# Interleaving the odd layer's attention with its projections and its output projection

## The chip, the cores and the metric

The kernel runs on one core of a Trainium2 chip. The metric is the device time of one execution in microseconds (us). All times of instructions come from one profiled execution of the kernel before.

## The reference, cut to what matters

The reference is a model of eight sublayers over one sequence of 256 tokens with 1024 features, all in float32. Six of them come first (feed-forward blocks, a hybrid mixer and a latent attention), then an even and an odd attention layer. The change is in the last of them, the odd layer. For a normed input `u` it computes

- 16 projections of `u` (1024 features in): queries, keys, values and gates of a causal attention with 8 heads of 64 (`cq`, `ck`, `cv`, `cz`), and of a second attention with 8 query heads (`dq`), whose keys and values come in three kinds: selected, window and compressed (`kv`), with gate rows `dz` and branch gates `dg`
- a norm for each head on queries and keys: `x * rsqrt(mean(x * x) + 1e-6) * gain`
- compressed keys and values: 15 blocks of 32 tokens through a two-layer network, `silu(x @ w1) @ w2`
- softmax attention with a distance penalty for each pair of heads; for the second attention the three branches are weighted by `sigmoid(dg)` and summed
- the products of the attention outputs with `silu(cz)` and `silu(dz)`, and `x = x + out @ w_out`.

## The kernel before, in words

TensorE multiplies in pairs of halves: each float32 weight and source is split into a high part (a rounding, on ScalarE, `split_hi`) and a low part (a subtraction, on VectorE, `split_lo`), and a product is three matmuls (`product`, line 837). Weights come through a ring of seven 1 MB slots, filled by DMAs that SyncE issues in the order in which tiles were made; a slot is free again when its `split_lo` is done.

The odd layer is three stages, with all engines drained between them.

1. `projections` (line 1078): 16 jobs, each 256 output columns, 8 steps over the input features (`kt`), 48 matmuls. A job's result stays in one of four banks until ScalarE takes it (`take`). ScalarE in turn `j` splits the weights of job `j + 2`, runs the hook `act_mid[j]` and takes job `j`; VectorE subtracts and runs the hooks `post`, three jobs behind. Seven of the jobs are followed by the head norm (`HeadNorms`): a matmul that sums squares (`sums`, line 2744), a logarithm and an exponential on ScalarE (`rstd`), and the multiplication on VectorE (`apply`, lines 3022 to 3033). The network for compressed keys and values is spread over hooks (`hidden`, `silu_h`, `second`, `take_kv`, `key_sums`, `key_norm`). The four gate jobs end in ScalarE's Silu, straight from the bank (line 2982).
2. `attention` (line 1360): 16 `Pair`s of heads, each with two query halves, so 32 units. A unit is: logits on TensorE (line 1392), penalty and row maximum on VectorE (line 1499), exponential on ScalarE (line 1457), division by the row sum on VectorE (lines 1509 to 1525), transposes on TensorE (line 1405), a copy on ScalarE (line 1472), and for every second unit the product with the values (line 1420). Logits, transposes and outputs alternate between two sets of banks. Step `i` issues the logits of unit `i`, the transposes of `i - 2`, and the value product of `i - 3`.
3. `out_proj` (line 1305): the attention output in `uT` is split, and four jobs of 24 matmuls of 512 columns follow. The last additions (line 3224) and the output DMAs end the kernel.

Of the kernel before, what the change touches and what calls it, by code (L numbers as in the profile page):

```python
# [128 lines left out]
def two_blocks_kernel(nc, D, out, stop=99):  # L129
    with ExitStack() as ctx:  # L130
# [277 lines left out]
        class Opening:  # L408
# [71 lines left out]
            def pe(self, pe):  # L480
                pass
# [864 lines left out]
        class Pair:  # L1346


            def __init__(self, heads, bias, out, times=None, weight=None, causal=True, keys=SEQ, first=True, last=True,
                         joint=False):  # L1350
                self.heads, self.bias, self.out, self.times, self.weight = heads, bias, out, times, weight
                self.causal, self.keys, self.first, self.last, self.joint = causal, keys, first, last, joint

# [1360 lines left out]

        class HeadNorms:


            def __init__(self):
# [19 lines left out]
            def sums(self, pe, j):  # L2738
# [3 lines left out]
                if i >= 2:  # L2742
                    pe.wait_ge(head_rstd.sem, head_rstd.base + i - 1)
                nc.tensor.matmul(PB[4 + i % 2][:, :], table("blocks"), self.sq[:, i % 2, :], start=True, stop=True) \  # L2744
                    .then_inc(head_sums.sem, head_sums.up())

            def rstd(self, act, j):
# [6 lines left out]
                nc.scalar.activation(r, PB[4 + i % 2][:, :], ACT.Ln, bias=eps[:, 1:2], scale=1.0 / 64) \  # L2754
# [24 lines left out]
        def even_layer(head):  # L2779
# [6 lines left out]
            norms = HeadNorms()  # L2786
# [164 lines left out]
        def odd_layer(head):  # L2951
# [17 lines left out]
            norms = HeadNorms()  # L2969
# [15 lines left out]
            jobs, post, pe_pre, act_post, act_mid, phi = [], {}, {}, {}, {}, []  # L2985
# [9 lines left out]
            tile, k, k0, fill, _ = proj_T(w, o_kv, 2 * P, ksw)  # L2995
            jobs.append((tile, k, k0, fill, take_cmp))

# [6 lines left out]
            def add_pe(dve):  # L3004
                gains(dve)
# [10 lines left out]

            post[0] = add_pe
# [20 lines left out]
            def phi_tiles(c):  # L3038
# [3 lines left out]
                return cols_tile(w, c, 2 * P)  # L3042

            for n, (c0, dst) in enumerate(((o_cq, cqT), (o_ck, ckT), (o_dq, dqT), (None, None))):
                for t in range(1 if dst is None else 2):
                    j = len(jobs)
                    x = ksw if dst is None else dst[:, 2 * t:2 * t + 2, :]
                    if dst is None:
                        make = lambda: halves_tile(o_kv + 256, o_kv + 512)
                    elif j == 5:  # L3050
                        make = lambda c=c0 + 256 * t: phi_tiles(c)
                    else:
                        make = lambda c=c0 + 256 * t: cols_tile(w, c, 2 * P)
                    jobs.append(norms.job(j, make, x))
                    pe_pre[j + 2] = lambda pe, j=j: norms.sums(pe, j)
                    act_mid[j + 2] = lambda act, j=j: norms.rstd(act, j)
                    post[j] = lambda dve, j=j, n=n, t=t, x=x: apply(dve, j, n, t, x)
# [3 lines left out]

            jobs.append((lambda: cols_tile(w, o_dg, 24), KT, 0, gate_fill,
                         lambda copy, bank: copy(dgT[0:24, :], bank[0:24, 0:SEQ])))
            jobs += [proj_tok(w, o_cv + 256 * t, 256, cv[:, :, 256 * t:256 * t + 256]) for t in range(2)]
            jobs.append((lambda: halves_tile(o_kv + 384, o_kv + 640), KT, 0, fill_tok(256, KT),
                         lambda copy, bank: copy(vsw, bank[:, :].rearrange("p (a t) -> p a t", a=TT))))
            for c0, dst in ((o_cz, czT), (o_dz, dzT)):
                jobs += [silu_T(c0 + 256 * t, dst[:, 2 * t:2 * t + 2, :]) for t in range(2)]
            j_gate = 8

            def hidden(pe):
                norms_before(pe)
                pe.wait_ge(cmp_source.sem, cmp_source.base + 1)
                for i in range(2):
# [3 lines left out]
                    for l in range(16):  # L3078
                        last = nc.tensor.matmul(PB[6 + i][:, 0:2 * N_CMP], wv[:, l, :], XB[i][:, l, 0:2 * N_CMP],  # L3079
                                                start=l == 0, stop=l == 15)  # L3080
# [3 lines left out]
            norms_before = pe_pre[5]  # L3084
            pe_pre[5] = hidden

            def silu_h(act):
                for i in range(2):
                    act.wait_ge(phi_used.sem, phi_used.base + i + 1)
                    nc.scalar.activation(h1[i][:, 0:2 * N_CMP], PB[6 + i][:, 0:2 * N_CMP], ACT.Silu) \  # L3090
                        .then_inc(cmp_hidden[i].sem, cmp_hidden[i].up())
                log_exp_tables()

            act_post[5] = silu_h

            def second(pe):
                sums_before(pe)
                pe.wait_ge(cmp_hidden[0].sem, cmp_hidden[0].base + 1)
                nc.tensor.matmul(PB[6][:, 64:64 + 2 * N_CMP], phi_w2[:, 0:2, :].rearrange("p i n -> p (i n)"),
                                 h1[0][:, 0:2 * N_CMP], start=True, stop=True).then_inc(cmp_out[0].sem, cmp_out[0].up())  # L3100
                pe.wait_ge(cmp_hidden[1].sem, cmp_hidden[1].base + 1)
                for g in range(2):
                    last = nc.tensor.matmul(PB[7][0:N_CMP, 64 + 64 * g:128 + 64 * g],
# [3 lines left out]
            sums_before = pe_pre[7]  # L3107
            pe_pre[7] = second

            def take_kv(act):  # L3110
                act.wait_ge(cmp_out[0].sem, cmp_out[0].base + 1)
                k = PB[6][:, 64:64 + 2 * N_CMP]
                nc.scalar.copy(kcT[:, :, 0:N_CMP], k.rearrange("p (g n) -> p g n", g=2))
                nc.scalar.activation(kc_sq, k, ACT.Square).then_inc(cmp_hidden[0].sem, cmp_hidden[0].up())
                act.wait_ge(cmp_out[1].sem, cmp_out[1].base + 1)
                nc.scalar.copy(vc[0:N_CMP, :, :].rearrange("p g d -> p (g d)"), PB[7][0:N_CMP, 64:192]) \
                    .then_inc(cmp_hidden[1].sem, cmp_hidden[1].up())

            act_post[7] = take_kv

            def key_sums(pe):
                last_sums(pe)
# [160 lines left out]
```

## Time and profile before

| what | value |
| --- | --- |
| median of 3 runs | 1590.43 us (1585.94 to 1590.82) |
| span of the profiled execution | 1601.1 us; no separate time is given for it |
| TensorE busy | 1480.9 us, 92% of the span |
| VectorE busy | 1149.2 us, 72% |
| ScalarE busy | 868.2 us, 54% |
| granted TensorE clock, mean of the span | 0.949 |
| odd layer's projections, attention, output (us from the span's start) | 1382.3 to 1491.4, 1491.4 to 1571.2, 1571.2 to 1601.1 |

Busy time counts an engine's work and not its waits; a granted clock of 1.00 is 2.4 GHz and 0.50 is 1.2 GHz, and a value between them is a mean over a stretch that had both.

### The profile page before, as it was taken

The page shows a single profiled execution, that of the slowest core. Times are in us where ns is not written, and L with a number is a line of the kernel's source. Part 1 is how long each engine was busy: PE and PEld are TensorE (multiplying, and loading weights), DVE is VectorE, ACT ScalarE, POOL GpSimd, SP SyncE. Part 2 cuts the span into 40 slices and gives each one's busy share as a digit, 9 for nine tenths or more (in the row PEclk, how much of TensorE's full clock was granted, in tenths as well). Part 3 has the DMA queues.
Part 4 walks back from the last instruction along what each step waited for, and adds up shares of the span by engine and source line. Part 5 has one row for each costly group of instructions (what it writes and reads, how often), then busy time and mean ns, then how long its engine had stood idle before and what let it go on. Part 6 is the DMA issues. An engine that isn't in the chain of part 4 may idle for free. (4 is left out here: it accounts for less than half of the span.)

```text
span 1601.1 us, 23384 instructions
## 1 busy us (share of the span) xinstructions
PE 1480.9 (92%) x8807; PEld 1264.3 (79%) x8807; DVE 1149.2 (72%) x2059; ACT 868.2 (54%) x1615; POOL 0.2 (0%) x4
## 2 busy tenths in 40 slices
PE   3999999997989999999998998899989997999898
PEld 3888879997778888888886876788878985899645
DVE  6888878968589887898888567875575537525454
ACT  1554545644565545655445565655548937565453
POOL 0000000000000000000000000000000000000000
PEclk9999999999999999999999999999998988989657
DMA  9999768530049887498883253675555432553000
GB/s 370 345 318 338 271 225 266 181 106 1 1 149 328 296 304 262 137 328 311 290 310 124 65 183 116 223 234 203 184 184 172 145 119 93 147 163 127 1 1 27
DMA packets 197382, 306.14 MB, mean 191 GB/s; under 512 B 10552, under 2 KB 158999, under 8 KB 197271
## 3 DMA queue, kind: packets, MB, share of 16 engines
q1 hardware_dynamic: 196464, 304.40, 56.0%
q8 instruction: 70, 1.15, 0.3%
q10 hardware_dynamic: 806, 0.26, 0.1%
q14 instruction: 42, 0.34, 0.1%
HBM read 303.59 MB, written 1.05 MB: 190 GB/s over the span
## 5 line engine op out<-in xcount | busy, mean ns | idle before, releaser
L915 PE MATMUL bank<-u_hi_lo,w_hi 128*128 128x512 f32 x1344 | 472.6, 396 | 9.9 <-DVE arena L981 9.9
L914 PE MATMUL bank<-u_hi_lo,w_lo 128*128 128x256 f32 x1176 | 327.9, 279 | 0.0
L970 DVE TENSOR_TENSOR w_lo<-weight_ring,w_hi 128x1024 fp32r<-128x1024 f32 x264 | 308.0, 1220 | 17.4 <-ACT w_hi L940 16.7
L915 PEld LDWEIGHTS bank<-u_hi_lo,w_hi 128*128 128x128 f32 x1344 | 246.1, 188 | 62.2 <-DVE arena L981 13.9
L940 ACT CAST w_hi<-weight_ring 128x1024 fp32r<-128x1024 f32 x264 | 260.7, 1047 | 41.0 <-DMA weight_ring<-in_ffn_w_gate_dram 27.0
L914 PEld LDWEIGHTS bank<-u_hi_lo,w_lo 128*128 128x128 f32 x1176 | 221.7, 189 | 7.3
L1161 DVE TENSOR_TENSOR wp_lo<-weight_ring,wp_hi 128x1024 fp32r<-128x1024 f32 (+4 forms) x149 | 167.4, 1163 | 41.8 <-ACT wp_hi L1128 41.3
L837 PE MATMUL bank<-src_hi,wp_hi 128*128 128x256 f32 (+2 forms) x672 | 191.1, 298 | 2.1 <-ACT src_hi L434 1.7
L837 PE MATMUL bank<-src_hi,wp_lo 128*128 128x256 f32 (+2 forms) x672 | 180.9, 284 | 0.0
L837 PE MATMUL bank<-src_lo,wp_hi 128*128 128x256 f32 (+2 forms) x672 | 180.8, 284 | 0.0
L1128 ACT CAST wp_hi<-weight_ring 128x1024 fp32r<-128x1024 f32 (+4 forms) x149 | 143.4, 1007 | 40.2 <-PE bank L837 38.1
L353 DVE SCALAR_TENSOR_TENSOR zT<-weight_ring,silu_c,zT 128x1024 f32<-128x1024 f32 x126 | 161.6, 1282 | 4.7 <-DMA weight_ring<-in_mod_w_dram 2.0
L837 PE MATMUL bank<-w_hi,hidden_hi 128*128 128x512 f32 x352 | 140.6, 400 | 0.0
L837 PE MATMUL bank<-w_hi,hidden_lo 128*128 128x512 f32 x352 | 137.1, 389 | 0.0
L837 PE MATMUL bank<-w_lo,hidden_hi 128*128 128x512 f32 x352 | 137.0, 389 | 0.0
L837 PEld LDWEIGHTS bank<-src_hi,wp_hi 128*128 128x128 f32 (+2 forms) x672 | 126.2, 194 | 8.7 <-issue 6.7
L837 PE MATMUL bank<-wp_hi,src_hi 128*128 128x256 f32 (+2 forms) x356 | 117.6, 349 | 14.6 <-ACT wp_hi L1128 14.6
L837 PEld LDWEIGHTS bank<-src_lo,wp_hi 128*128 128x128 f32 (+2 forms) x672 | 124.4, 191 | 3.5 <-issue 3.2
L837 PEld LDWEIGHTS bank<-src_hi,wp_lo 128*128 128x128 f32 (+2 forms) x672 | 124.3, 191 | 0.3
L952 ACT COPY arena<-bank 128x256 f32<-128x256 f32 x88 | 33.0, 375 | 168.2 <-PE bank L915 168.2
L837 PE MATMUL bank<-wp_lo,src_hi 128*128 128x256 f32 (+2 forms) x356 | 111.9, 331 | 0.0
L837 PE MATMUL bank<-wp_hi,src_lo 128*128 128x256 f32 (+2 forms) x356 | 109.6, 323 | 0.0
(358 smaller groups left out, 2200.7 us busy)
## 6 DMA issues: line engine op xcount, KB each, us to landing
weight_ring<-in_mod_w_dram SPq DMA_DIRECT2D x72, 1024.0 KB, 6.8
weight_ring<-in_ffn_w_gate_dram SPq DMA_DIRECT2D x44, 1024.0 KB, 5.9
weight_ring<-in_ffn_w_up_dram SPq DMA_DIRECT2D x44, 1024.0 KB, 5.5
weight_ring<-in_ffn_w_down_dram SPq DMA_DIRECT2D x44, 1024.0 KB, 8.2
weight_ring<-in_hyb_w_in_dram SPq DMA_DIRECT2D x16, 1024.0 KB, 8.3
weight_ring<-in_w_in_e_dram SPq DMA_DIRECT2D x16, 1024.0 KB, 6.4
weight_ring<-in_w_in_o_dram SPq DMA_DIRECT2D x13, 1024.0 KB, 6.1
weight_ring<-in_hyb_w_out_dram SPq DMA_DIRECT2D x4, 1024.0 KB, 5.0
```

The source lines that it names most:

```text
L353: ins = nc.vector.scalar_tensor_tensor(out=acc, in0=tile.w[:, k, :], scalar=c, in1=acc, op0=ALU.mult, op1=ALU.add)
L837: last = nc.tensor.matmul(out, lhs[l], rhs[r], start=start and i == 0, stop=stop and i == len(terms) - 1, skip_group_check=group)
L914: nc.tensor.matmul(bank[:, 0:SEQ], w[1], u[:, 0:SEQ], start=False, stop=False, skip_group_check=True)
L915: last = nc.tensor.matmul(bank[:, :], w[0], u, start=kt == 0, stop=kt == KT - 1, skip_group_check=True)
L940: nc.scalar.copy(part_view(wh, n, part), raw).then_inc(w_hi.sem, w_hi.up())
L952: nc.scalar.copy(part_lo[:, 1, :], gate_up_bank(j, 1)[:, SEQ:2 * SEQ]).then_inc(up_half.sem, up_half.up())
L970: nc.vector.tensor_tensor(part_view(wl, n, part), raw, part_view(wh, n, part).bitcast(F32), ALU.subtract).then_inc(w_lo.sem, w_lo.up())
L1128: nc.scalar.copy(view(wh, n, ka, kb, tile), tile.w[:, ka:kb, :]).then_inc(w_hi.sem, w_hi.up())
L1161: nc.vector.tensor_tensor(view(wl, n, ka, kb, tile), tile.w[:, ka:kb, :], view(wh, n, ka, kb, tile).bitcast(F32), ALU.subtract) \
```

## The change

One new stage `merged` takes the place of the odd layer's three. The 16 projection jobs come in another order: the second attention's inputs first. From job 6 on, TensorE runs steps of the attention between the `kt` steps of a job: two in jobs 6 and 7, three in jobs 8 to 15 (before `kt` 0, 3 and 6), and eight more in the four output jobs (16 to 19). VectorE and ScalarE run the same steps at the end of their turn for that job, behind the splits of the next job's weights and behind the hooks. Banks are shared out anew: logits have one set (banks 0 and 1) and transposes one (bank 6), norm sums one (bank 2), the small products one (bank 3); projection results have two in place of four, and weight pieces four slots in place of six. Gate rows are no longer ScalarE's Silu: ScalarE writes `exp(-z)` and a copy of `z`, and VectorE computes `z / (1 + exp(-z))` with a reciprocal (`Gates`). The attention outputs are split for the output projection (`mix_hi`, `mix_lo`) as each quarter is done.

```diff
+        class Steps:
+            def pe(self, pe, i):
+                if i < len(units):
+                    if i >= 1:
+                        pe.wait_ge(biased.sem, biased.base + 2 * i)
...
+                    for hh in range(2):
+                        q, k, _, _ = pairs[n].heads[hh]
+                        last = nc.tensor.matmul(PB[hh][:, 0:w], q[:, a * P:(a + 1) * P], k[:, 0:w], start=True, stop=True)
...
+                if 2 <= i < len(units) + 2:
+                    u = i - 2
+                    pe.wait_ge(rows_ready.sem, rows_ready.base + u + 1)
+                    if u >= 1:
+                        pe.wait_ge(probsT_copied.sem, probsT_copied.base + u)
...
+        def merged(jobs, steps, ticks, w_out, order, mix_at, mix_in, head, at_pe, at_act, at_dve):
+            n_proj, slots, piece = len(jobs), 4, KT * P
...
+            @block.scalar
+            def _(act):
...
+                def split_hi(j):
+                    for n, ka, kb, tile in pieces[j]:
+                        act.wait_ge(loaded[tile.slot], tile.need)
+                        if n >= slots:
+                            act.wait_ge(w_used.sem, w_used.base + n - slots + 1)
+                        nc.scalar.copy(view(wh, n, ka, kb, tile), tile.w[:, ka:kb, :]).then_inc(w_hi.sem, w_hi.up())
...
+                head.act(act, split_hi, sh)
+                log_exp_tables()
+                split_hi(1)
+                for j in range(1, n_jobs + 1):
+                    if j + 1 < n_jobs:
+                        split_hi(j + 1)
+                    if j - 1 < n_proj:
+                        act.wait_ge(w_used.sem, w_used.base + pieces[j - 1][-1][0] + 1)
+                        jobs[j - 1][4](nc.scalar.copy, PB[4 + (j - 1) % 2]).then_inc(job_taken.sem, job_taken.up())
+                    for run in at_act.get(j, ()):
+                        run(act)
+                    for i in sorted(tick_no.get(j, {}).values()):
+                        steps.act(act, i)
+                    if j in mix_of:
+                        m = mix_of[j]
+                        act.wait_ge(*mix_in(m))
...
+                        nc.scalar.copy(mixed(m)[0], mixed_src(m)).then_inc(mix_hi.sem, mix_hi.up())
...
+            def _(dve):
...
+                for j in range(n_jobs):
+                    if j + 1 < n_jobs:
+                        split_lo(j + 1)
+                    for run in at_dve.get(j, ()):
+                        run(dve)
+                    for i in sorted(tick_no.get(j, {}).values()):
+                        steps.dve(dve, i)
...
+            def _(pe):
...
+                for j in range(1, n_proj):
+                    for run in at_pe.get(j, ()):
+                        run(pe)
+                    if j >= 2:
+                        pe.wait_ge(job_taken.sem, job_taken.base + j - 1)
+                    fill = jobs[j][3]
+                    for n, ka, kb, tile in pieces[j]:
+                        pe.wait_ge(w_lo.sem, w_lo.base + n + 1)
+                        w = (view(wh, n, ka, kb, tile), view(wl, n, ka, kb, tile))
+                        for kt in range(ka, kb):
+                            if kt in tick_no.get(j, {}):
+                                steps.pe(pe, tick_no[j][kt])
+                            last = fill(PB[4 + j % 2], (w[0][:, kt - ka, :], w[1][:, kt - ka, :]), kt,
+                                        (sh[:, kt, :], sl[:, kt, :]))
+                        last.then_inc(w_used.sem, w_used.up())
...
+        class Gates:
...
+                def take(copy, bank):
+                    nc.scalar.activation(self.e, bank[:, :], ACT.Exp, scale=-1.0).then_inc(z_exp.sem, z_exp.up())
+                    return copy(z, bank[:, :])
...
+            def finish(self, dve, j, z):
+                dve.wait_ge(z_exp.sem, z_exp.base + self.of_job[j] + 1)
+                dve.wait_ge(job_taken.sem, job_taken.base + j + 1)
...
+                nc.vector.tensor_scalar(self.e, self.e, 1.0, 1e30, ALU.add, ALU.min).then_inc(vstep.sem, vstep.up())
+                dve.wait_ge(vstep.sem, vstep.count)
+                nc.vector.reciprocal(self.e, self.e).then_inc(vstep.sem, vstep.up())
+                dve.wait_ge(vstep.sem, vstep.count)
+                nc.vector.tensor_tensor(z, z, self.e, ALU.mult).then_inc(z_done.sem, z_done.up())
...
-            norms = HeadNorms()
+            norms = HeadNorms((2,))
...
-            def silu_T(c0, dst):
-                tile, k, k0, fill, _ = proj_T(w, c0, 2 * P, dst)
-                return tile, k, k0, fill, lambda copy, bank: nc.scalar.activation(
-                    dst.rearrange("p a t -> p (a t)"), bank[:, :], ACT.Silu)
...
+            def head_job(n, t):
...
+                at(at_pe, j + 2, lambda pe: norms.sums(pe, j))
+                at(at_act, j + 2, lambda act: norms.rstd(act, j))
+                at(at_dve, j + 3, lambda dve: apply(dve, j, n, t, x))
+
+            def gate_rows_job(c0, dst, t):
...
+                at(at_act, j, lambda act: z_rows.before(act, j))
+                at(at_dve, j + 1, lambda dve: z_rows.finish(dve, j, z))
...
+            head_job(2, 0)
+            head_job(3, 0)
             jobs.append((lambda: cols_tile(w, o_dg, 24), KT, 0, gate_fill,
...
+            head_job(2, 1)
+            gate_rows_job(o_dz, dzT, 0)
+            head_job(0, 0)
+            head_job(1, 0)
+            head_job(0, 1)
+            gate_rows_job(o_dz + 256, dzT[:, 2:4, :], 0)
+            head_job(1, 1)
+            jobs += [proj_tok(w, o_cv + 256 * t, 256, cv[:, :, 256 * t:256 * t + 256]) for t in range(2)]
+            gate_rows_job(o_cz, czT, 0)
+            gate_rows_job(o_cz + 256, czT[:, 2:4, :], 0)
...
+            at(at_pe, 3, hidden)
+            at(at_act, 3, hidden_exp)
+            at(at_dve, 3, hidden_silu)
+            at(at_pe, 5, second)
+            at(at_pe, 5, turn_gates)
...
+            at(at_dve, 6, gates)
+            at(at_dve, 7, key_norm)
...
-            attention(pairs)
-            out_proj(D["w_out_o_2"][0], uT, 0)
+            steps = Steps(pairs)
+            ticks = {6: (0, 4), 7: (0, 4), **{j: (0, 3, 6) for j in range(8, 16)}, 16: (0, 2, 3), 17: (0, 2, 3), 18: (0, 2)}
+            merged(jobs, steps, ticks, D["w_out_o_2"][0], (2, 3, 0, 1), (12, 15, 17, 18),
+                   lambda m: (out_taken.sem, out_taken.base + 2 * m + 2), head, at_pe, at_act, at_dve)
```

So the jobs of the kernel after are: 0 the source of the compressed keys and values, 1 `dq`, 2 the selected and window keys, 3 `dg`, 4 the selected and window values, 5 `dq`, 6 `dz`, 7 `cq`, 8 `ck`, 9 `cq`, 10 `dz`, 11 `ck`, 12 and 13 `cv`, 14 and 15 `cz`, 16 to 19 the output.

## Rows read from the trace of the kernel before

**Rows 1.** Windows by stage: length, busy us (instructions) of engines, granted clock, DMA share, GB/s

```profile
1382.30:1491.40 109.10, 109.10 (x833) 104.82 (x832) 47.57 (x70) 64.27 (x94) 0.00 (x0) 0.95 0.45 137
1491.40:1571.20 79.80, 69.66 (x329) 37.71 (x328) 41.62 (x232) 40.90 (x162) 0.00 (x0) 0.58 0.00 1
1571.20:1601.10 29.90, 24.69 (x96) 19.87 (x96) 14.42 (x16) 9.86 (x12) 0.00 (x0) 0.88 0.09 35
```

**Rows 2.** Chain of work that ended last, odd layer: start us, us, what

```profile
1382.33 18.10 PE bank L837 x144
...
1432.12 0.86 PE bank L2744 x2
1432.98 5.74 PE bank L837 x48
...
1446.84 2.76 PE bank L837 x24
...
1572.88 24.71 PE bank L837 x96
```

**Rows 3.** Waits in the attention stage: us in total, times, longest us

```profile
DVE arena L1499 <- PE bank L1392: 44.0, 20, 15.0
ACT arena L1457 <- PE bank L1405: 30.6, 16, 2.8
```

**Rows 4.** Windows of 3 us, columns as in rows 1

```profile
1337.00:1340.00 3.00, 2.19 (x15) 1.45 (x14) 2.83 (x16) 2.69 (x12) 0.00 (x0) 1.00 0.00 0
1499.00:1502.00 3.00, 2.69 (x16) 1.37 (x16) 1.20 (x7) 2.26 (x10) 0.00 (x0) 0.50 0.00 0
1574.00:1577.00 3.00, 3.00 (x9) 2.33 (x8) 3.00 (x6) 3.00 (x5) 0.00 (x0) 0.50 0.00 0
1577.00:1580.00 3.00, 3.00 (x12) 2.36 (x11) 3.00 (x3) 2.08 (x3) 0.00 (x0) 0.74 0.00 0
1580.00:1583.00 3.00, 3.00 (x15) 2.49 (x14) 3.00 (x4) 2.00 (x2) 0.00 (x0) 1.00 0.00 0
```

**Rows 5.** Groups of the odd layer by line and form: count, busy us, mean ns

```profile
L1161 DVE TENSOR_TENSOR wp_lo<-weight_ring,wp_hi 128x1024 fp32r<-128x1024 f32 x38 | 44.5, 1219 | 12.0 <-ACT wp_hi L1128 12.0
...
L1128 ACT CAST wp_hi<-weight_ring 128x1024 fp32r<-128x1024 f32 x38 | 37.7, 1052 | 1.4 <-PE bank L837 1.4
...
L3028 DVE SCALAR_TENSOR_TENSOR arena<-arena,param_cols,gate_rows 64x256 f32<-64x256 f32 x8 | 3.8, 481 | 0.3 <-ACT gate_rows L2757 0.2
L3033 DVE SCALAR_TENSOR_TENSOR arena<-arena,gate_rows 128x256 f32<-128x256 f32 x8 | 3.5, 481 | 19.8 <-ACT gate_rows L2757 19.8
```

**Rows 6.** TensorE timeline in the even layer's attention: start us, us, operation

```profile
1331.68 0.88 PE L1420 MATMUL bank<-arena 128*64 128x256 f32 x8
1332.48 0.70 PE L1392 MATMUL bank<-arena 64*128 64x256 f32 x4
1333.12 0.44 PE L1405 MATMUL bank<-tables_sb,arena 128*128 128x128 f32 x2
1333.49 0.49 PE L1392 MATMUL bank<-arena 64*128 64x128 f32 x4
```

**Rows 7.** VectorE timeline of two units in the odd layer's attention

```profile
1513.85 0.43 DVE L1499 CUSTOM_DVE_ANT_0 arena<-bank,tables_sb 128x256 f32<-128x256 f32 x1 [2.39 <-PE bank L1392]
...
1515.26 0.42 DVE L1443 TENSOR_TENSOR uT<-bank,arena 128x256 f32<-128x256 f32 x1
...
1516.25 0.73 DVE L1525 TENSOR_SCALAR arena<-arena 128x256 f32<-128x256 f32 x2
```

**Rows 8.** VectorE groups of the whole span by form

```profile
L1509 DVE RECIPROCAL arena<-arena 128x2 f32<-128x2 f32 x64 | 10.3, 161 | 2.0 <-ACT arena L1457 1.5
...
L756 DVE TENSOR_SCALAR zT<-x_tok,norm_cols 128x512 f32<-128x512 f32 x4 | 1.8, 483 | 0.1
...
L2401 DVE TENSOR_TENSOR arena<-arena 128x512 f32<-128x512 f32 x2 | 1.4, 693 | 0.1
...
L3168 DVE RECIPROCAL arena<-arena 128x48 f32<-128x48 f32 x1 | 0.5, 453 | 0.0
...
L1758 DVE RECIPROCAL arena<-arena 128x8 f32<-128x8 f32 x1 | 0.2, 196 | 0.0
```

More of the change, by code:

```diff
@@ L3041, in phi_tiles @@
                     phi.append(Tile([(lambda ap: ap.rearrange("p (l n) -> p l n", l=16), src)]))
[L3042 to L3057, printed above, removed]
+                return make()
@@ new lines, in head_job @@
+            def head_job(n, t):
+                j = len(jobs)
+                if n == 3:
+                    x, make = ksw, lambda: with_phi(lambda: halves_tile(o_kv + 256, o_kv + 512))
+                else:
+                    c0, dst = ((o_cq, cqT), (o_ck, ckT), (o_dq, dqT))[n]
+                    x, make = dst[:, 2 * t:2 * t + 2, :], lambda: cols_tile(w, c0 + 256 * t, 2 * P)
+                jobs.append(norms.job(j, make, x))
+                at(at_pe, j + 2, lambda pe: norms.sums(pe, j))
+                at(at_act, j + 2, lambda act: norms.rstd(act, j))
+                at(at_dve, j + 3, lambda dve: apply(dve, j, n, t, x))
@@ L3062, in odd_layer @@
+            at(at_dve, 2, add_pe)
+            tile, k, k0, fill, _ = proj_T(w, o_kv, 2 * P, ksw)
+            jobs.append((tile, k, k0, fill, take_cmp))
+            head_job(2, 0)
+            head_job(3, 0)
             jobs.append((lambda: cols_tile(w, o_dg, 24), KT, 0, gate_fill,
                          lambda copy, bank: copy(dgT[0:24, :], bank[0:24, 0:SEQ])))
-            jobs += [proj_tok(w, o_cv + 256 * t, 256, cv[:, :, 256 * t:256 * t + 256]) for t in range(2)]
             jobs.append((lambda: halves_tile(o_kv + 384, o_kv + 640), KT, 0, fill_tok(256, KT),
@@ L3091, in silu_h, with hidden_silu @@
                         .then_inc(cmp_hidden[i].sem, cmp_hidden[i].up())
-                log_exp_tables()
-            act_post[5] = silu_h
+            def hidden_silu(dve):
+                for i in range(2):
+                    dve.wait_ge(cmp_hidden[i].sem, cmp_hidden[i].base + 1)
+                for i in range(2):
+                    h = h1[i][:, 0:2 * N_CMP]
+                    nc.vector.tensor_scalar(h, h, 1.0, 1e30, ALU.add, ALU.min).then_inc(vstep.sem, vstep.up())
+                    dve.wait_ge(vstep.sem, vstep.count)
+                    nc.vector.reciprocal(h, h).then_inc(vstep.sem, vstep.up())
+                    dve.wait_ge(vstep.sem, vstep.count)
+                    nc.vector.tensor_tensor(h, h, small[:, 32 * i:32 * i + 2 * N_CMP], ALU.mult) \
+                        .then_inc(cmp_hidden[i].sem, cmp_hidden[i].up())
@@ L3171, in gates @@
                     first = dg[:, a, :].rearrange("p (h c) -> p h c", c=3)[:, :, 0:1]
-                    nc.vector.tensor_scalar(first, first, table("cmp_seen")[:, a:a + 1], None, ALU.mult)
-            post[12] = gates
-            act_post[15] = lambda act: log_exp_tables()
-            projections(jobs, uT, post=post, act_post=act_post, pe_pre=pe_pre, act_mid=act_mid, head=head)
-            norms.close()
-            for sig in (cmp_source, *cmp_hidden, *cmp_out, phi_used, gate_step):
-                sig.close()
+                    ins = nc.vector.tensor_scalar(first, first, table("cmp_seen")[:, a:a + 1], None, ALU.mult)
+                ins.then_inc(vstep.sem, vstep.up())
+                dve.wait_ge(vstep.sem, vstep.count)
+            at(at_pe, 3, hidden)
[3 more added lines that the diff above has]
+            at(at_pe, 5, turn_gates)
+            at(at_act, 5, take_kv)
+            at(at_act, 5, exp_gates)
+            at(at_pe, 6, key_sums)
+            at(at_dve, 6, gates)
+            at(at_act, 6, key_rstd)
+            at(at_dve, 7, key_norm)
             heads = [(head_of(cqT, h), head_of(ckT, h), lambda st, h=h: cv[:, st, h * 64:(h + 1) * 64], slopes8[h])
@@ L3188, in odd_layer @@
                           lambda st, h=h: vc[0:N_CMP, h // 4, :], slopes8[h]) for h in range(8)]
-            pairs = [Pair(heads[2 * p:2 * p + 2], same_bias(causal), uT[:, p, :], times=czT[:, p, :]) for p in range(4)]
+            applied = lambda n: (head_applied.sem, head_applied.base + n)
+            taken = lambda j: (job_taken.sem, job_taken.base + j + 1)
+            pairs = []
             for p in range(4):
```

364 lines of the change are left out of this document (313 added, 51 removed).

## The prediction

> **What bounds the kernel now.** I read the windows by stage first, because the change touches only the last 219 us. In the projections TensorE is busy in all of 109.1 us at a granted clock of 0.95; in the attention it is busy in 69.7 of 79.8 us, but at 0.58; the output stage has 0.88 [rows 1]. So TensorE sets the length of each of the three stages, and in the attention it does so at the lower of its two levels. The waits of that stage say the same: VectorE's first operation of a unit waits 44.0 us in all for the logits (15.0 of them once, at the stage's start), ScalarE 30.6 us for the transposes [rows 3]. The chain of work gives TensorE's prices at full clock: a projection job 5.74 us, a norm sum 0.86, the job for `dg` 2.76, and 24.71 for the 96 output matmuls [rows 2]. The windows of 3 us give the clock's behaviour: in the odd attention 0.50 with 2.69 of 3 us busy, in a stretch of the even attention 1.00 with only 2.19 busy, and the output stage begins at 0.50 and is back at 1.00 by 1580 [rows 4]. The mean of 0.74 in the window from 1577 means that the lower level lasted until about 1578.6, that is 5.7 us of dense matmuls, which cost 2.8 us more than at full clock [rows 2, 4].
>
> I count from the first projection matmul, 1382.3, to the last output matmul, 1597.6: 215.3 us [rows 2]. The head ahead of it and the last additions and DMAs behind it stay. The weights are not the bound: DMA engines are 45% busy in the projections and idle in the attention [rows 1]; the two tiles for the compression move from job 5 to job 2 in SyncE's queue, and the tile that needs the first one's slot again is that of job 7.
>
> **TensorE's own work.** It is not removed, only moved. In the attention stage it is 69.7 us at a mean clock of 0.58, so about 40.4 us at full clock, 1.26 per unit [rows 1]. A causal pair of units at full clock reads 0.80 (values), 0.64 and 0.49 (logits), 0.37 and twice that (transposes), together 3.0 [rows 6]; units with 15 keys are cheaper, so I keep 1.26. Of it about 0.45 is logits. If TensorE never waited, the gain would be 79.8 less 40.4, and another 2 at the drained border before the output stage: some 40 us. That is one end for the sum; the rest is about what TensorE will wait for.
>
> **The wait that takes the place of the old ones.** In each job VectorE runs its units only behind the split of the next job's weights, and ScalarE can make the second half of that split only when TensorE has ended the previous job (four slots for pieces). From that end as zero: two roundings, the first of which overlaps the end of ScalarE's units by a little, until 1.9 us; the second subtraction, until about 3.3 [rows 5]; then the hook, h; then a step of the units. Two steps take 1513.85 to 1516.98, less 0.37 for the output multiplication, so 1.4 each [rows 7]. At 4.7 + h TensorE can issue the transposes of its second slot. It could have been there at 3.9 (one unit 1.26, three `kt` 2.15, logits 0.45), or 4.7 with a norm sum. Behind it come 0.8 of that unit, three `kt`, a third unit and two `kt`, 5.65 in all. **A later job thus lasts 10.4 + h**, of which TensorE works about 9.6. ScalarE isn't the bound: 64.3 us over 16 projection jobs and 40.9 over 32 units make 4.0 + 3 x 1.3 = 7.9 per job [rows 1]. VectorE's splits, 2.4, and three units, 4.1, are 6.5 without hooks. The two banks cost nothing: ScalarE takes a job some 3 us into the next one, and the bank is wanted again only at its end. ScalarE's Silus and its switches between tables go, and save nothing, for it waited on TensorE there.
>
> **The hooks.** An `apply` costs 0.9 (two of 0.48), and that of job 2 eight of 0.48, 3.9 [rows 5]. The new one is `finish`. Its reciprocal runs over 512 columns, which no row shows. Three forms lie on a line: 0.161 for 2 columns, 0.196 for 8, 0.453 for 48, so 6.4 ns a column, and 512 columns give 3.4 us [rows 8]. From below the bound is a plain operation of that size, 0.48. I take 3.4, since the three rows leave no bend. With the scalar operation, 0.5, and the multiplication, 0.7 [rows 8], `finish` is 4.6 us, four times, where ScalarE's Silu was hidden. All units of the job are queued behind it on VectorE, and TensorE waits for them. The Trainium skill ("VectorE: DVE Perf Modes", section "First, the fixed hardware budget") says that a reciprocal is an iterative division with a repeat count of 8, at the 0.96 GHz of its specifications; my estimate from that is 8 x 512 / 0.96 = 4.3 us, and by it the sum below would be 3.5 us longer. The rows' slope is flatter, and I keep it.
>
> **The sum at full clock.**
> - Jobs 0 to 5, with the compression network: before, the same stretch took 1382.33 to 1432.12, 49.8 us, with six full jobs and two norm sums after the first three jobs' one [rows 2]. Now one full job is the `dg` job (2.98 less), one sum is gone (0.86 less), and `second` and the gates' transposes, some 0.9, come in: 46.9. The chain through `hidden_silu` is hidden by the `dg` job and job 4.
> - Job 6: two units, the first behind the split and `gates`: 2.3 + 1.1 + 0.5 (row maxima), then logits 0.6 and four `kt` 2.9: 7.4.
> - Job 7: split 2.3 (ScalarE is through earlier), `finish` 4.6, `key_norm` 0.25, a step 1.4, transposes 0.6, four `kt` 2.9: 12.1.
> - Jobs 8 to 15: 8 x 10.4 = 83.2; hooks 5 x 0.9 + 2 x 4.6 = 13.7; 0.6 for a `mix_hi` ahead of a split: 97.5.
> - Jobs 16 to 19: at full clock an output matmul is (24.71 - 2.8) / 96 = 0.228 [rows 2, 4]. Job 16 has the fourth `finish`: 3.9 + 4.6 + 1.4, then 0.7, two quarters of 1.37 and the last unit's 2.4: 15.0. Job 17: four quarters 5.5 and 3.1 of units: 8.6. Job 18: values, two quarters, then 1.6 until the last quarter of the attention output is multiplied and split: 5.1. Job 19: 36 matmuls, 8.2. Together 36.9.
>
> 46.9 + 7.4 + 12.1 + 97.5 + 36.9 = 200.8, which is 14.5 less than 215.3.
>
> **The clock.** Four waits, in jobs 7, 11, 15 and 16, are 4 to 6 us long (0.8 + h less what TensorE still has). The odd attention ran at 0.50, and it took 5.7 us of dense work in the output stage until the clock was up again [rows 2, 4]. No row shows the mixture, nor a wait of this length inside a job. Per long wait the cost lies between nothing and 2.8; since ScalarE and VectorE catch up by about 1.0 while TensorE is slow, I take 1.8, in all 7. That leaves **7.3 us gained**. The profiled span is 10.7 above the median of the runs; I take the difference off the median: 1590.4 - 7.3 = 1583.
>
> **Rivals.**
> - *The clock stays low (slower).* If TensorE's mixture of dense and sparse work counts as little as the odd attention did, which stayed at 0.50 while 90% busy [rows 4], a later job needs 2 x 9.6 = 19.2 us in place of 12.2 with its hooks. Two such jobs use up the 14.5 us; all ten from job 6 on would end some 55 above before. Against it: the dense half of each job, and the even attention's 1.00 at 73% busy [rows 4]. The Trainium skill ("TensorE: Matmul & The Clock Gate", section "HAM oscillation — how this bites in real kernels") tells of a kernel in which each wait throttled the engine again, so that every stretch began at the low level. By that rule all four waits would cost the full 2.8, 4 us more than I take.
> - *The gain is larger.* If long reciprocals cost no more than other operations, 4 x 2.9 goes, and with it the long waits and the clock's fall: 14.5 + 11.7, so 1564. For it speaks only that no row has a long one; if the reciprocals stay and just the clock holds, 1576.
> - *The waits eat everything.* Step order makes TensorE wait for VectorE once more in each job, at the third slot too, if the step there takes longer than the 2.15 of three `kt`; at 1.4 and 0.9 for the exponential behind it this is near. At 0.9 more in eight jobs the 7.3 are gone: 1590.
>
> **How the numbers follow.** About 0.3%, 4.8 us, is what a measurement of this kernel can tell from no change. My forecast (four long waits, part of the clock lost, 1576 to 1590) has 0.45; of it 0.33 is below 1585.6. The larger gain has 0.20, the waits that eat all 0.13, the low clock 0.22. So faster 0.53, same 0.12 + 0.13 = 0.25, slower 0.22. The range goes from 1564, the larger gain, to 1604, where two jobs' worth of low clock beyond the 14.5 are lost; what is left out is mostly a clock that stays low throughout, and the TensorE bound below.
>
> **What would show it.** In the profile after, the reciprocal of 128x512 should read about 3.4 us, four times; TensorE's idle time should stand before the transposes of the new `pe`, with VectorE's row weights as the releaser, about 0.8 + h per job; jobs 8 to 15 should take 97 to 105 us; the granted clock should be 0.9 or so, with dips behind the four waits. If TensorE is busy without gaps at 1.00, the chain through the split was wrong and the gain nears 40; if it is busy without gaps at 0.50, the first rival holds. A DMA wait on a weight tile would be something I ruled out.

## The result and the profile after

The kernel after takes **1598.41 us** (median of 5 runs, 1596.91 to 1599.74) against 1590.41 of the kernel before in the same session (5 runs, 1584.81 to 1590.82): a ratio of 1.0057 with a 95% interval of 1.004 to 1.0074. It is slower by 8.0 us, where 7.3 us of gain were forecast.

The chain of work of the kernel after, in the odd layer, beside [rows 2] (start, us, engine, what is written, line):

```profile
1381.92 18.08 PE bank L837 x144
...
1422.84 5.96 PE bank L837 x48
...
1433.56 3.08 PE bank L837 x24
...
1439.38 3.37 DVE arena L3088
1442.77 0.70 DVE arena L3090
...
1446.42 3.79 PE bank L837 x24
1450.29 1.05 ACT wp_hi L2924
...
1551.69 1.44 PE bank L837 x12
...
1584.62 8.51 PE bank L837 x36
```

The stretch from the first to the last odd matmul is 1381.92 to 1593.13, **211.2 us**; the prediction's sum with its clock term said about 208. The borders of the prediction's groups of jobs stand in the same rows: job 5 ends at 1428.80, job 6 at 1436.64, job 7 at 1450.21, job 15 at 1553.13.

The costliest groups of the kernel after (line, engine, operation, count, busy, mean ns), beside [rows 5, 8]:

```profile
L2955 DVE TENSOR_TENSOR wp_lo<-weight_ring,wp_hi 128x1024 fp32r<-128x1024 f32 x38 | 45.8, 1224 | 25.1 <-ACT wp_hi L2924 24.9
L2924 ACT CAST wp_hi<-weight_ring 128x1024 fp32r<-128x1024 f32 x38 | 38.8, 1045 | 14.5 <-PE bank L837 14.5
L3088 DVE RECIPROCAL arena<-arena 128x512 f32<-128x512 f32 x4 | 13.4, 3353 | 0.1
```

The long reciprocal is there four times, at 3.35 us. Its waits are in the jobs that the prediction named, but one operation earlier than it said: not ahead of the transposes with the row weights as the releaser, but ahead of the logits, which wait for VectorE's penalty and row maximum (line 2830) of the unit before. This is TensorE's timeline there in jobs 7, 11, 15 and 16 (in brackets the idle time and its releaser):

```profile
1444.32 0.70 PE L2749 MATMUL bank<-arena 64*128 64x256 f32 x4 [3.18 <-DVE arena L2830]
...
1491.38 0.80 PE L2749 MATMUL bank<-arena 64*128 64x128 f32 x4 [4.41 <-DVE arena L2830]
...
1543.11 0.80 PE L2749 MATMUL bank<-arena 64*128 64x128 f32 x4 [4.61 <-DVE arena L2830]
...
1562.20 1.23 PE L2749 MATMUL bank<-arena 64*128 64x256 f32 x4 [3.81 <-DVE arena L2830]
```

Windows of the kernel after, beside [rows 4] (columns as in [rows 1]: busy time of TensorE first, granted clock third from the end):

```profile
1448.00:1460.00 12.00, 11.60 (x97) 10.01 (x97) 6.16 (x25) 6.80 (x21) 0.00 (x0) 0.98 0.25 89
1460.00:1472.00 12.00, 11.64 (x82) 8.70 (x81) 6.93 (x24) 8.04 (x22) 0.00 (x0) 1.00 0.26 87
1442.00:1448.00 6.00, 3.37 (x17) 3.03 (x18) 4.37 (x17) 2.68 (x11) 0.00 (x0) 0.75 0.27 93
1490.00:1496.00 6.00, 4.24 (x18) 2.89 (x19) 3.29 (x15) 2.48 (x10) 0.00 (x0) 0.50 0.01 4
1544.00:1550.00 6.00, 5.69 (x24) 4.50 (x24) 1.16 (x7) 1.30 (x6) 0.00 (x0) 0.50 0.01 1
1562.00:1568.00 6.00, 5.79 (x20) 3.83 (x20) 2.70 (x14) 2.70 (x10) 0.00 (x0) 0.51 0.01 3
```

The longest waits of the kernel after in the odd stretch, beside [rows 3] (engine and line that waits, what ended it, us in total, times, longest):

```profile
ACT arena L2794 <- DVE arena L2830: 35.4, 16, 5.4
DVE arena L2830 <- PE bank L2749: 34.1, 14, 6.0
ACT arena L2794 <- PE bank L2761: 28.3, 15, 5.8
```

VectorE still waits for logits and ScalarE for transposes; new is that ScalarE's exponential waits for VectorE's row maxima, up to 5.4 us, where VectorE is in a hook. Jobs 8 and 9 run at 0.98 to 1.00, so the rival of a clock that stays low is out; the clock falls to 0.50 behind each of the four long waits (0.75 is the mean of a window that had both levels). So far nearly everything stands as forecast, and yet the sign is wrong. My theory from here: the sum for the kernel after was nearly right, and what it was set against was not. The profiled execution of the kernel before was itself an untypically long one, in just the stretch that I counted from.

### The profile page after: what moved, and what is told of

It is laid out like the page before. It is cut to its first block and busy times, and to the rows that moved or that the text cites. A ratio compares the mean times of both kernels' runs of the same rounds, so it can differ in the third digit from the quotient of the medians.

```text
span 1596.6 us, 23438 instructions
## 1 busy us (share of the span) xinstructions
PE 1464.3 (92%) x8807; PEld 1256.2 (79%) x8807; DVE 1168.9 (73%) x2077; ACT 858.7 (54%) x1610; POOL 0.2 (0%) x4
## 5 line engine op out<-in xcount | busy, mean ns | idle before, releaser
L837 PE MATMUL bank<-src_hi,wp_hi 128*128 128x256 f32 (+1 forms) x672 | 193.8, 302 | 2.2 <-ACT src_hi L434 1.7
L837 PE MATMUL bank<-src_hi,wp_lo 128*128 128x256 f32 (+1 forms) x672 | 183.1, 287 | 0.0
L837 PE MATMUL bank<-src_lo,wp_hi 128*128 128x256 f32 (+1 forms) x672 | 183.0, 287 | 0.0
L1161 DVE TENSOR_TENSOR wp_lo<-weight_ring,wp_hi 128x1024 fp32r<-128x1024 f32 (+4 forms) x110 | 122.5, 1151 | 28.6 <-ACT wp_hi L1128 28.1
L837 PEld LDWEIGHTS bank<-src_hi,wp_hi 128*128 128x128 f32 (+1 forms) x672 | 127.7, 196 | 11.3 <-issue 9.0
L837 PEld LDWEIGHTS bank<-src_lo,wp_hi 128*128 128x128 f32 (+1 forms) x672 | 126.1, 193 | 2.6 <-issue 2.2
L837 PEld LDWEIGHTS bank<-src_hi,wp_lo 128*128 128x128 f32 (+1 forms) x672 | 125.9, 193 | 0.5
L1128 ACT CAST wp_hi<-weight_ring 128x1024 fp32r<-128x1024 f32 (+4 forms) x110 | 105.2, 998 | 38.6 <-PE bank L837 38.6
L837 PE MATMUL bank<-wp_hi,src_hi 128*128 128x256 f32 (+2 forms) x340 | 110.0, 338 | 13.1 <-ACT wp_hi L1128 12.0
L837 PE MATMUL bank<-wp_lo,src_hi 128*128 128x256 f32 (+2 forms) x340 | 105.8, 325 | 0.0
```

What stands on the lines that cost most here:

```text
L837: last = nc.tensor.matmul(out, lhs[l], rhs[r], start=start and i == 0, stop=stop and i == len(terms) - 1, skip_group_check=group)
L1128: nc.scalar.copy(view(wh, n, ka, kb, tile), tile.w[:, ka:kb, :]).then_inc(w_hi.sem, w_hi.up())
L1161: nc.vector.tensor_tensor(view(wl, n, ka, kb, tile), tile.w[:, ka:kb, :], view(wh, n, ka, kb, tile).bitcast(F32), ALU.subtract) \
```

## The experiments

Of each profiled execution I also give the stretch from the first to the last odd matmul, since the part of the kernel ahead of it is the same code and its end differs by up to 6 us between executions (1377.8 to 1384.2). Such a stretch belongs to one execution, a median to all of a run.

**The kernel before, again.** No edit.

> The kernel before, unchanged, with the span and clock of every timed execution. Theory (the profiled execution was not one of the timed kind): spans stand 1.8 us below their times, as they do in the kernel after, so about 1583 to 1589, and a profile of such an execution has an attention stage of 66 to 70 us at a clock well above 0.58, with projections (109 us) and output stage (27 to 30 us) as before. Rival (profiling stretches this kernel by 10.7 us and the kernel after not): the span is 1601 again, the attention 80 us at 0.58, while the times stay at 1590.

It took 1587.89 us (1583.59 to 1593.39, 12 runs), ratio 0.9991 (0.9975 to 1.0007), with spans 1.8 us below the times in every run. So a span is a time less 1.8, and the execution with the span of 1601.1 had taken about 1602.9, longer than any of the 39 timed here (up to 1594.96 among those it was set against). This execution's own span is 1591.2 and its attention 73.5 us, beyond the 1583 to 1589 and the 66 to 70 that were expected, but it took 1592.99 us and was one of the longer ones. Two more executions were profiled:

> The kernel before, unchanged, for another profiled execution. Theory (the profiled execution from which the prediction counted was an untypical one, with its attention stage of the odd layer at a granted clock of 0.58 for 80.8 us): the stretch from the first to the last odd matmul, 215.3 us there, comes out at 202 to 211, the attention stage at 70 to 77 us, and the stage's mean clock above 0.62; the span is 1.8 us below the time of that execution. Rival (215.3 is what this stretch takes, and a profile adds some 10 us): 214 to 217.

> The same as the run ahead of it, a third profiled execution: 202 to 211 us by the theory, 214 to 217 by the rival. If the stretch is the one part of the kernel that varies, the spans of the four profiled executions differ by as much as their stretches do, within 2 us.

They took 1588.81 and 1589.92 us. The chain of work in `before_again`, then in `before_p2` (`before_p3` differs by under 0.1 us in each length):

```profile
1381.11 18.12 PE bank L837 x144
...
1490.83 1.33 ACTq L1150
...
1564.30 23.37 PE bank L837 x96
1587.70 0.69 DVE x_tok L3224
```

```profile
1381.54 18.07 PE bank L837 x144
...
1491.22 1.33 ACTq L1150
...
1559.21 24.32 PE bank L837 x96
1583.55 0.69 DVE x_tok L3224
```

| execution of the kernel before | span | odd stretch | attention, from its first step to the first output matmul | mean granted clock (from 1491 to 1573, 1565, 1560 and 1560) |
| --- | --- | --- | --- | --- |
| the one of [rows 1 to 8] | 1601.1 | 215.3 | 80.8 (1492.04 to 1572.88) | 0.58 |
| `before_again` | 1591.2 | 206.6 | 73.5 | 0.69 |
| `before_p2` | 1587.0 | 202.0 | 68.0 | 0.78 |
| `before_p3` | 1588.1 | 202.0 | 68.0 | 0.79 |

The theory holds against its rival, though the stretch came out at the lower border of what it expected and the attention, at 68.0 us, below the 70: up to 14.1 us of span lie between executions of one kernel, 13.3 of them in the odd stretch and 12.8 in its attention. The expectation's second part holds too: from the first execution to these two, spans differ by 13.0 to 14.1, stretches by 13.3. What differs is the granted clock. These are windows of 9 us, two of the first execution and then four of `before_p2`:

```profile
1503.00:1512.00 9.00, 8.39 (x36) 4.78 (x38) 5.75 (x30) 5.12 (x20) 0.00 (x0) 0.50 0.01 2
1512.00:1521.00 9.00, 8.68 (x41) 4.96 (x38) 4.76 (x23) 3.38 (x14) 0.00 (x0) 0.50 0.00 0
```

```profile
1503.00:1512.00 9.00, 7.18 (x56) 4.26 (x56) 6.65 (x35) 6.50 (x26) 0.00 (x0) 1.00 0.01 2
1512.00:1521.00 9.00, 6.80 (x56) 3.97 (x52) 6.58 (x41) 5.72 (x25) 0.00 (x0) 1.00 0.01 2
...
1530.00:1539.00 9.00, 8.32 (x36) 3.98 (x32) 5.04 (x28) 4.38 (x19) 0.00 (x0) 0.50 0.00 0
...
1548.00:1557.00 9.00, 6.80 (x52) 3.55 (x50) 5.22 (x30) 5.40 (x23) 0.00 (x0) 1.00 0.01 3
```

In the first execution the clock was 0.50 to 0.69 in every such window from 1494 to 1575. What a unit takes at either level is seen in the chain, from one value product to the next, which is a pair of units. The first fence is `before_again` at a granted 1.00, the second the execution of [rows 4] at 0.50:

```profile
1504.26 0.88 PE bank L1420 x8
1508.01 0.88 PE bank L1420 x8
1511.76 0.88 PE bank L1420 x8
```

```profile
1505.68 1.56 PE bank L1420 x8
...
1511.09 1.56 PE bank L1420 x8
...
1516.50 1.55 PE bank L1420 x8
```

A unit takes 1.87 us at the one and 2.7 at the other. The 1.26 us of TensorE's work alone are not reached even at full clock, for TensorE then waits (busy in 7.18 and 6.80 of 9 us in the windows above). My estimate from these two lengths and the mean clocks of the table: 32 units come to 80.7, 73.9, 69.2 and 68.7 us, beside the measured 80.8, 73.5, 68.0 and 68.0. So the clock's share accounts for nearly all of the difference; why it stayed low longer in one execution than in another, no run here shows.

**The kernel after, again.** No edit.

> The kernel after, unchanged, beside the others of this group on the same chip: 1596 to 1600, and a spread of its executions under 4 us, where the kernel before has 10.

It took 1596.26 us (1588.75 to 1598.48, 9 runs), ratio 1.0043 (1.0027 to 1.0059): slower, as before. The spread of 9.7 us is not under 4; this kernel varies too. Its odd stretch is 211.2 us once more.

**The gate rows without VectorE's reciprocal.** ScalarE computes `1 / (1 + exp(-z))` as `exp(-ln(1 + exp(-z)))`, and VectorE only multiplies.

```diff
                     nc.scalar.activation(self.e, bank[:, :], ACT.Exp, scale=-1.0).then_inc(z_exp.sem, z_exp.up())
...
+                    nc.scalar.activation(self.e, self.e, ACT.Ln, bias=eps[:, 2:3]).then_inc(z_exp.sem, z_exp.up())
...
+                    nc.scalar.activation(self.e, self.e, ACT.Exp, scale=-1.0).then_inc(z_exp.sem, z_exp.up())
...
-                nc.vector.tensor_scalar(self.e, self.e, 1.0, 1e30, ALU.add, ALU.min).then_inc(vstep.sem, vstep.up())
...
-                nc.vector.reciprocal(self.e, self.e).then_inc(vstep.sem, vstep.up())
```

> The kernel after, but 1 / (1 + exp(-z)) of the gate rows is made on ScalarE as exp(-ln(1 + exp(-z))), so VectorE's scalar operation and reciprocal (3.9 us, four times) go, and ScalarE gets two passes of 0.6 us in four jobs. Theory (the long hooks set the length of jobs 7, 11, 15 and 16, and the clock falls behind each): 15.6 us less from the hooks and up to 8 from the clock, 1574 to 1583. Rival (the long hooks are covered, the split at each job's start is what binds): 1594 or more.

1582.14 us (1577.01 to 1585.14, 10 runs), ratio 0.9955 (0.994 to 0.9971), odd stretch 196.6. That is inside the theory's range, near its upper end.

**The gate rows as before the change.** Only `Gates` is undone: ScalarE's Silu takes the four jobs, and a hook of the next job brings its other table back.

```diff
-                    nc.scalar.activation(self.e, bank[:, :], ACT.Exp, scale=-1.0).then_inc(z_exp.sem, z_exp.up())
-                    return copy(z, bank[:, :])
+                    return nc.scalar.activation(z, bank[:, :], ACT.Silu)
...
-                at(at_dve, j + 1, lambda dve: z_rows.finish(dve, j, z))
+                at_act.setdefault(j + 1, []).insert(0, lambda act: log_exp_tables())
```

> The kernel after with only the gate rows undone: ScalarE's Silu straight from the bank, as in the kernel before, with the two table loads of 1.28 us in each of the four gate jobs, and nothing on VectorE. Theory (the long hook is the change's largest cost, and ScalarE has room for 2.6 us): 18 us of hooks and up to 8 of clock go, some 3 come back through ScalarE: 1575 to 1584. Rival (table loads ahead of the units delay them as much as the hook did): 1590 or more.

1577.53 us (1575.76 to 1579.26, 5 runs), ratio 0.9934 (0.9918 to 0.995), odd stretch 192.7. This is inside the theory's range. Beside the kernel after on the same chip it is 18.7 us less: the four `finish` hooks are more than the whole loss, and the interleaving without them gains 10.3 us on the kernel before. The 18.7 is a net figure, for ScalarE's part is not free: TensorE now waits up to 2.7 us for its copy of the transposes (of 10.4 us in all, 1.7, 2.7 and 2.2 in jobs 7, 11 and 15), where it waited 3.2 to 4.6 for VectorE:

```profile
PE bank L2761 <- ACT zT L2810: 10.4, 11, 2.7
```

The spread is 3.5 us.

**The clock behind the long waits.** Dense matmuls, whose results nobody reads, go to the free bank 3 ahead of the waits in jobs 7, 11 and 15, so that TensorE works through them. Job 16 has no free bank, and its wait stays.

```diff
+                if i in (3, 14, 26):
+                    for _ in range(26 if i == 3 else 36):
+                        nc.tensor.matmul(PB[3][:, 0:SEQ], self.filler[:, 0:P], self.filler, start=True, stop=True)
```

> The kernel after with dense matmuls on TensorE (26 of 256 columns in job 7, 36 each in jobs 11 and 15, their results unused) just ahead of the logits for which it waits behind the long hook; the wait itself stays. Job 16's wait is left empty. Theory (each long wait also costs some 1.8 us by the low clock behind it): the clock stays at 1.00 behind the three waits and 4 to 7 us go, 1591 to 1595. Rival (the clock's fall costs nothing, since VectorE sets the pace there): 1597 to 1600.

1590.35 us (1586.68 to 1593.81, 11 runs), ratio 1.0014 (1.0002 to 1.0025), odd stretch 204.1. The time lies just below the expected 1591 to 1595, the 5.9 us less than the kernel after inside the expected 4 to 7. In the windows of this run the clock holds at the three filled places and falls only behind job 16:

```profile
1436.00:1448.00 12.00, 11.60 (x91) 10.17 (x90) 9.59 (x20) 6.64 (x16) 0.00 (x0) 1.00 0.28 88
...
1484.00:1496.00 12.00, 11.22 (x90) 9.84 (x89) 8.53 (x24) 3.67 (x14) 0.00 (x0) 1.00 0.27 88
...
1532.00:1544.00 12.00, 11.00 (x89) 9.62 (x87) 8.38 (x19) 3.32 (x12) 0.00 (x0) 1.00 0.01 2
...
1556.00:1568.00 12.00, 11.43 (x52) 7.84 (x52) 7.55 (x28) 6.27 (x17) 0.00 (x0) 0.80 0.01 2
```

So the clock costs 5.9 us at three waits by the medians (7.1 by the stretches), 2.0 to 2.4 each on average. The three are not alike: by the end of each job's last matmul, job 7 lasts 13.6 us in the kernel after and 12.2 here, job 11 18.6 and 15.5, job 15 17.7 and 14.9, so 1.4, 3.1 and 2.8. What is left of the 18.7, 12.8 us, I put down to the waits themselves and the fourth fall of the clock; that is a difference and not a measurement.

**Units ahead of splits.** Weights are split two jobs ahead, with a fifth slot, and the splits stand behind the units in ScalarE's and VectorE's turns; the gates' scratch moves into `uT`.

```diff
-            n_proj, slots, piece = len(jobs), 4, KT * P
+            n_proj, slots, piece = len(jobs), 5, KT * P
...
-                    if j + 1 < n_jobs:
-                        split_lo(j + 1)
                     for run in at_dve.get(j, ()):
...
+                    if j + 2 < n_jobs:
+                        split_lo(j + 2)
```

> The kernel after, with weights split two jobs ahead (five slots for pieces in place of four; the gate rows' scratch moves into the attention output's buffer) and the split put behind the units in each engine's turn. Theory (TensorE waits in each job for units that are queued behind the split and the hook): 0.8 us in each later job, the 0.9 of the applies and some 2.5 of each long hook go: 1576 to 1584. Rival (the split is only moved, and TensorE then waits for the low parts of weights): 1595 to 1602.

1593.99 us (1585.31 to 1596.81, 12 runs), ratio 1.0026 (1.0008 to 1.0043), odd stretch 209.3: outside both expectations, and about 2 to 4 us below the kernel after. The windows show where it works and where not:

```profile
1448.00:1460.00 12.00, 12.00 (x95) 9.67 (x95) 6.15 (x28) 7.46 (x22) 0.00 (x0) 1.00 0.28 89
1460.00:1472.00 12.00, 12.00 (x92) 9.48 (x92) 7.16 (x24) 8.32 (x22) 0.00 (x0) 1.00 0.27 89
...
1520.00:1532.00 12.00, 10.80 (x90) 8.98 (x90) 7.35 (x26) 7.54 (x22) 0.00 (x0) 1.00 0.01 1
```

In jobs 8 and 9 TensorE no longer waits at all (11.60 and 11.64 in the same windows of the kernel after), and they last 10.1 and 10.3 us in place of 10.5 and 10.7. In job 14, the third window, it idles as much as ever, 1.2 of 12 us. And the long waits for VectorE are hardly shorter (engine and line that waits, what ended it, us in total, times, longest), beside the longest of 4.6 us in the kernel after:

```profile
PE bank L2749 <- DVE arena L2830: 16.2, 6, 4.4
```

The chain in jobs 12 to 14 again reads rounding (line 2924), subtraction (2956), then the units: the split of a job is now queued behind the units of the job before, but it still stands ahead of the next units, and I read it so that a turn that has fallen behind stays behind. The same splits with ScalarE's gate rows tell the two apart, with the logarithm and with the Silu:

> The two edits together. Theory: nothing but TensorE's own work is left in jobs 8 to 15, 9.6 us each with sums, and the clock stays at 1.00: 1566 to 1574. Rival (the clock falls with the mixture of dense and sparse work once no long wait is there to blame): a clock under 0.9 from job 6 on, and 1580 or more.

> The change without the gate rows on VectorE (ScalarE's Silu as before), and with the weights split two jobs ahead behind the units. Theory (what units first can save is the wait of 0.8 us in the jobs without a hook; behind a long hook it saves nothing): 1572 to 1577, 1 to 5 less than with the Silu alone (1577.5). Rival (without the long hooks the order of split and units is hidden, as the third unit of a job gives VectorE its time back): 1577 to 1580.

With the logarithm it took **1575.86 us** (1575.65 to 1576.84, 4 runs), ratio 0.9921 (0.99 to 0.9943), odd stretch 189.2, which is 6.3 us less than the logarithm alone, and misses its expectation of 1566 to 1574 by 2. It counted on 9.6 us in each of the jobs 8 to 15; in this trace the eight take 91.1 us, of which TensorE waits 7.4, so its own work is about 10.5 each (at a clock of 0.91 to 1.00). With the Silu it took **1575.71** (1569.89 to 1578.26, 6 runs), ratio 0.9909 (0.9892 to 0.9925), odd stretch 189.5, which is 1.8 us less than the Silu alone and inside its expectation; by the medians that is inside what these runs can tell (they are of two sessions, in which the kernel before differs by 2.1), by the stretches it is 3.2. These two are the best versions, 13 to 14 us faster than the kernel before; which of them is better can't be told.

**A full clock in the old attention.** One float32 matmul of 256 columns per unit, into a logits bank that the logits then overwrite, is added to the kernel before.

```diff
+                    for _ in range(filled):
+                        nc.tensor.matmul(logits_bank(u, 0)[:, 0:SEQ], ident, table("causal")[:, 0:SEQ], start=True, stop=True)
```

> The kernel before with one more float32 matmul of 256 columns on TensorE ahead of each unit's logits in the odd layer's attention (overwritten by them), 0.43 us at full clock and 0.85 at half. Theory (the length of that stage is set by how long the clock is low, which the sparse work decides): the clock rises, and the spread of the executions shrinks; in time 0 to 5 us less. Rival (the clock doesn't answer to such work): 32 units longer by 0.4 to 0.85 us, 1602 to 1616.

1590.68 us (1588.05 to 1596.92, 12 runs), ratio 1.0025 (1.0012 to 1.0038): neither. The clock did rise, to 0.96 and then 1.00 in each window of 9 us from 1503 to 1566, where the theory wants it. But the chain shows a pair of units at 4.38 us where 3.75 stood above, some 10 us over 32 units, which the added work takes itself, so its attention lasts 73.3 us. And the spread is 8.9 us, as without the filling. The execution with this trace was the second longest of the twelve, 1596.85 us, with the clock up in nearly all of the stage. So the clock of this stage is not the only thing that varies between executions; what else does, is open. In this execution the odd stretch began at 1384.19, 1.5 to 3.1 us later than in the four of the kernel before.

## Why the prediction was wrong

**The step that failed is the last one of the sum: "The profiled span is 10.7 above the median of the runs; I take the difference off the median."** This reads the 10.7 us as an offset that both kernels share. They are not: a span lies 1.8 us below its time, and the rest, some 12 us, was this execution's own slow odd attention, part of the stretch from which the sum took its 215.3 us. With the 202.0 us of the two executions nearest the median (1588.81 and 1589.92 us), the same sum reads 208 - 202 = 6 us slower, 1596; by the measured stretches it is 211.2 - 202.0 = 9.2, and by the medians 8.0. The rest of the miss, some 3 us, is what the sum itself came out short. The signs were at hand: the same code ran at 1.00 in the even attention and at 0.50 in the odd one [rows 4, 6], so the low clock need not belong to the kernel; and three timed runs lay within 4.9 us, while the profile was 10.3 above the longest of them. Both should have made a rival: that the gain is set against a stretch that is typically 10 us shorter.

The steps before it, one by one:

| part | predicted | after |
| --- | --- | --- |
| jobs 0 to 5 | 46.9 | 46.9 |
| job 6 | 7.4 | 7.8 |
| job 7, with 1.8 for the clock | 13.9 | 13.6 |
| jobs 8 to 15, with 2 x 1.8 | 101.1 | 102.9 |
| jobs 16 to 19, with 1.8 | 38.7 | 40.0 |
| together | 208.0 | 211.2 |

- *What bounds the kernel.* "TensorE sets the length of each of the three stages" holds for the first trace. At full clock the attention is a chain through all engines, 1.87 us a unit, so the reserve that an interleaving could take was smaller than [rows 1] made it: the stage is 68.0 us and not 80.8 in the two executions nearest the median.
- *A later job.* The length came out right, but by luck in its parts. Predicted were 10.4 us without a hook and 11.3 with an `apply`; by the end of each job's last matmul, jobs 8, 9, 10, 12, 13 and 14, which have no long hook, take 10.5, 10.7, 11.6, 11.5, 10.8 and 11.4. In these six TensorE works 10.4 us a job on average, not 9.6, and waits 0.7 (0.4 in jobs 8 and 9, 1.2 to 1.3 in 12 and 14), not 0.8 and the hook on top. Even without any wait, in the run with the units ahead of the splits, jobs 8 and 9 take 10.1 and 10.3. Less the 5.74 of the job and a norm sum in three of the six, that leaves some 1.4 us for a unit between the `kt` steps, and not 1.26; the causal pair of [rows 6], 3.0 for two units, was nearer. Of the short waits, those of jobs 8 to 10 and half of those in 12 and 14 end with ScalarE's copy of the transposes (line 2810), which the prediction had not named. No weight tile is waited for.
- *A sum.* The terms written for job 16 (3.9 + 4.6 + 1.4, 0.7, two quarters of 1.37, and 2.4) make 15.7 and not 15.0. With them the group of jobs 16 to 19 reads 39.4 with its clock term, beside the measured 40.0, and the gain 6.6 in place of 7.3.
- *The hook.* 4.6 us predicted; the chain has 3.37 and 0.70 for reciprocal and multiplication, and 0.35 of the operation ahead of them. The line through three short forms gave 3.4 for the long one, and 3.353 was measured. The Trainium skill ("VectorE: DVE Perf Modes", section "First, the fixed hardware budget") gives the reciprocal a repeat count of 8, from which my estimate was 4.3; the measured 3.353 does not agree with that estimate.
- *The clock.* 1.8 us for a long wait was taken, between 0 and 2.8; three of them measured 2.0 to 2.4 on average, 1.4 in job 7 and about 3 in jobs 11 and 15, one of them beyond the 2.8. The Trainium skill ("TensorE: Matmul & The Clock Gate", section "HAM oscillation — how this bites in real kernels") tells of a kernel in which each wait for a DMA throttled the engine again; the traces agree for the four waits of 3.2 to 4.6 us, each of which was followed by a granted 0.50. With waits of 0.4 us each in jobs 8 and 9 the clock stays at 0.98 to 1.00.
- *The rivals.* The low clock, which had the side that came, did not: not one mixed stretch stayed low. The waits at a third slot did not come either.

So where did the interleaving's gain go? Into the four hooks: the overlap gains 10.3 us on the kernel before, measured without them; the hooks, with the clock that they cost and net of what ScalarE's Silu costs in their place, take 18.7.

## What to carry to other kernels

Before a sum is made against one profiled execution, see how its span stands to the timed runs; where it is off by more than the change is worth, find the stretch that holds the difference, and give the case in which that stretch is typically shorter a chance of its own. When work is moved from one engine onto another in an interleaved stage, cost its longest single instruction first: here four hooks with a 3.4 us instruction each, ahead of the units in VectorE's turn, cost 18.7 us together, some 6 of them through the clock at three of the four.

## What the runs showed of the hardware

The granted clock of the same sparse attention, on identical instructions, differed between executions: 0.50 to 0.69 throughout in one, and 1.00 for about half of the stage in two others, with 12.8 us between them. With one added matmul per unit it was 0.96 to 1.00 from 1503 to 1566, and the kernel's median was 2.8 us longer. The clock fell to 0.50 behind single waits of 3.2 to 4.6 us inside otherwise dense jobs, and not with waits of 0.4 us. VectorE's reciprocal costs about 6.3 ns for each further column from 2 up to 512 columns (161 and 3353 ns), and at 512 columns seven times the 0.48 us of a plain operation of that size [rows 8].
